# Fourier mixer of a diffusion trunk: half of the channel rows, and an output weight folded on chip

## What was changed

Only the Fourier mixers of layers 1 and 3 change in what they compute. The channel table keeps, per group, 129 cosine and 127 sine columns (256 columns instead of 512). Cosine rows are even in the channel index and sine rows odd, so the 256 outputs of a group are sums and differences of 128 pairs; instead of forming them, the kernel folds the output weight: the host reorders its rows, and VectorE makes sums and differences of row pairs in a float32 buffer WF and writes them into the ring as bf16. The cosine column 128 takes a place of its own: its four rows (EB) go by a small DMA to partition 0 of FB. Step two uses one table (cosine or sine) per output row tile. The projection of block 0 alternates with step two of block 1, that of block 1 with step two of block 2. PD2 holds one 256-position table instead of one of 512. CS is loaded once at the start of the program, PD1 and the first half of WF during the last part of the MLP before. For that, the hidden activations are laid out block by block. Step one's copies go to ScalarE up to tile 5.

```diff
-    cs256 = din("cs256", [128, 2, 512], BF16)
+    cs256 = din("cs256", [128, 2, 256], BF16)
+    DMA("sp", CS[:], cs256[:, :, :], [], [bCS])
...
+    def oproj(l, b, IN, bIN, li):
+        for dc in range(KC):
+            slv, bs_ = pre_wout[l][dc // 4]
+            bk, bb = next_bank()
+            for kc in range(KC):
+                MM(bk[:], slv[:, kc, (dc % 4) * 128:(dc % 4 + 1) * 128], IN[:, kc, blk(b)], kc == 0, kc == KC - 1,
+                   [bs_, bIN[kc][b]], [bb])
+            zstep(bk, bb, l, 2, dc, b)
+            ln_push(b, dc, PTT)
+            ln_sums(keep=3)
+            drive(background, 1 if dc < 4 else 2)
+            yield
+        background.append(ln_parts(li, b, 0))
...
+    def odd_pre(l, j, b):
+        if b == 0:
...
+            for t in range(2):
+                DMA("sp", PD1[t], pd1[t], [], [bPD1[t]])
+        elif b == 1:
...
+            DMA("sp", WF.rearrange("p k n -> p (k n)"), w_out_c[j, 0], [], [bWF])
...
+        def fold_w(h):
+            sv, bs_ = sls[h]
+            w1v, w2v = WF[:, 0::2, :], WF[:, 1::2, :]
+            STT(sv[:, 0::2, :], w2v, NOT0[:, 0:1], w1v, ALU.mult, ALU.add, [bWF, bNOT0], [bs_])
+            STT(sv[:, 1::2, :], w1v, NOT0[:, 0:1], w2v, ALU.mult, ALU.subtract, [bWF, bNOT0], [bs_])
+            if h == 0:
+                DMA("sp", WF.rearrange("p k n -> p (k n)"), w_out_c[j, 1], [], [bWF])
+            else:
+                DMA("sp", PD2.rearrange("p c s n -> p (c s n)"), pd2.rearrange("p c s n -> p (c s n)"), [], [bWF])
...
-        def step1(t, ys):
+        def step1(t, both):
             b = t // 4
-            for g in range(4):
+            for g0 in range(0, 4, 2):
                 bk, bb = next_bank()
-                MM(bk[:], HB[:, 2 * g, t * 128:(t + 1) * 128], CS[:, 0, :], True, False, [bHB[2 * g][b], bCS], [bb])
-                MM(bk[:], HB[:, 2 * g + 1, t * 128:(t + 1) * 128], CS[:, 1, :], False, True, [bHB[2 * g + 1][b], bCS], [bb])
-                if alt():
-                    ACOPY(Y[:, ys, g, :], bk[:], [bb], [bY[ys]])
+                for g in (g0, g0 + 1):
+                    gs = slice((g - g0) * 256, (g - g0 + 1) * 256)
+                    for kk in range(2):
+                        MM(bk[:, gs], HB[:, 2 * g + kk, t * 128:(t + 1) * 128], CS[:, kk, :], kk == 0, kk == 1,
+                           [bHB[2 * g + kk][b], bCS], [bb])
+                yv = Y[:, t, g0:g0 + 2, :].rearrange("p g n -> p (g n)")
+                if both and alt():
+                    VCOPY(yv, bk[:], [bb], [bY[t]])
                 else:
-                    VCOPY(Y[:, ys, g, :], bk[:], [bb], [bY[ys]])
+                    ACOPY(yv, bk[:], [bb], [bY[t]])
+
+        def step2(b, both):
...
+            for i in range(9):
+                bk, bb = next_bank()
+                if i == 0:
+                    ko, m, c = None, 4, 0
+                else:
+                    ko, m, c = i - 1, 128, (i - 1) % 2
...
+                if b < 2:
+                    for s_ in range(8):
+                        MM(bk[0:m, :], ysl(s_), PD1[b][:, c, s_, :], s_ == 0, s_ == 7, [bY[s_], bPD1[b]], [bb])
+                else:
+                    for sg in range(2):
+                        for s_ in range(2):
+                            t = 8 + 2 * sg + s_
+                            MM(bk[0:m, sg * 256:(sg + 1) * 256], ysl(t), PD2[:, c, s_, :], s_ == 0, s_ == 1, [bY[t], bWF], [bb])
+                if i == 0:
+                    ACT(EB, bk[0:4, :], AF.Identity, [bb], [bEB], scale=-1.0)
+                elif both and alt():
+                    VCOPY(FB[:, ko, blk(b)], bk[:], [bb], [bFB[ko][b]])
+                else:
+                    ACOPY(FB[:, ko, blk(b)], bk[:], [bb], [bFB[ko][b]])
+                yield
+            DMA("sp", FB[0:1, 1::2, blk(b)], EB, [bEB], [bFB[k][b] for k in range(1, KC, 2)])
 
         for t in range(8):
-            step1(t, t)
-            drive(background, 2)
-            trickle(1)
+            step1(t, t > 5)
+            drive(background, 1)
+        make_g2b2(0, l, 3, 2 * l)
+        for i, _ in enumerate(step2(0, True)):
+            drive(background, 1)
+            if i == 1:
+                fold_w(0)
+            if i == 6:
+                fold_w(1)
+            if i > 4:
+                trickle(1)
         drain_background()
...
-        for t in range(8, 12):
-            step1(t, t - 8)
...
+        run_interleaved([step2(1, False), oproj(l, 0, FB, bFB, 2 * l)])
         for t in range(8, 12):
+            step1(t, False)
+        run_interleaved([step2(2, False), oproj(l, 1, FB, bFB, 2 * l)])
+        run_all(oproj(l, 2, FB, bFB, 2 * l))
```

More of the change, by code:

```diff
@@ L211, in build_program @@
     pd1 = din("pd1", [2, 128, 2, 8, 512], BF16)
-    pd2 = din("pd2", [128, 2, 4, 512], BF16)
-    cs256 = din("cs256", [128, 2, 512], BF16)
+    pd2 = din("pd2", [128, 2, 2, 256], BF16)
+    cs256 = din("cs256", [128, 2, 256], BF16)
     w_ada = din("w_ada", [4, 12, 128, 4096])
@@ L246, in build_program @@
     SMALL = sb("SMALL", [128, 160])
+    CS = sb("CS", [128, 2, 256], BF16)
+    NOT0 = sb("NOT0", [128, 1])
     banks = [es.enter_context(nc.psum_tensor("pb%d" % i, [128, 512], F32)) for i in range(8)]
@@ L363, in build_program @@
     MIX0 = 0
-    HID = BIG[:, :].bitcast(BF16).rearrange("p (f t) -> p f t", f=FC)
+    HID = BIG[:, :].bitcast(BF16).rearrange("p (b f t) -> p b f t", b=NB, f=FC)
     bHID = [[Buf("HID%d_%d" % (f, b)) for b in range(NB)] for f in range(FC)]
@@ L374, in build_program @@
     P.add("dve", lambda e: e.memset(ST[:], 0.0), [], [bST])
+    bCS = Buf("CS"); bNOT0 = Buf("NOT0")
+    P.add("dve", lambda e: e.memset(NOT0[:], 1.0), [], [bNOT0])
+    P.add("dve", lambda e: e.memset(NOT0[0:1, :], 0.0), [bNOT0], [bNOT0])
     DMA("sp", PT[:], params[:, :], [], [bPT])
     DMA("sp", CF[:], cfd[:, :], [], [bCF])
+    DMA("sp", CS[:], cs256[:, :, :], [], [bCS])
     for kc in range(KC):
@@ L542, in load_wout, with load_w1pre @@
         pre_wout[l] = sls
[L544 to L547, removed]
+    def load_w1pre(l):
         w1pre[l] = []
@@ L553, in out_proj_and_ln, with run_all @@
             w1pre[l].append((slv, bs_))
[L555 to L569, removed]
+    def oproj(l, b, IN, bIN, li):
[11 more added lines that the diff above has]
+        background.append(ln_parts(li, b, 0))
+    def run_all(g_):
+        for _ in g_:
+            pass
     def run_interleaved(gens):
@@ L846, in even_mixer @@
         make_g2b2(0, l, 3, 2 * l)
-        out_proj_and_ln(l, w_out_ab[j], YAB, bYAB, 2 * l, 0)
+        load_w1pre(l)
+        for b in range(NB):
+            run_all(oproj(l, b, YAB, bYAB, 2 * l))
+    oddb = {}
+    def odd_pre(l, j, b):
+        if b == 0:
+            PD1 = [bigb(t * 4096, 4096).rearrange("p (c s n) -> p c s n", c=2, s=8) for t in range(2)]
+            bPD1 = [fenced_pe("PD1a"), fenced_pe("PD1b")]
+            oddb[l] = {"PD1": PD1, "bPD1": bPD1}
+            for t in range(2):
+                DMA("sp", PD1[t], pd1[t], [], [bPD1[t]])
+        elif b == 1:
+            WF = bigf(8192, 4096).rearrange("p (k n) -> p k n", k=8)
+            bWF = fenced_pe("WF")
+            oddb[l]["WF"] = (WF, bWF)
+            DMA("sp", WF.rearrange("p k n -> p (k n)"), w_out_c[j, 0], [], [bWF])
@@ L849, in odd_mixer @@
     def odd_mixer(l, j):
-        o = MIX0
+        PD1, bPD1 = oddb[l]["PD1"], oddb[l]["bPD1"]
+        WF, bWF = oddb[l]["WF"]
+        PD2 = bigb(8192, 512).rearrange("p (c s n) -> p c s n", c=2, s=2)
+        o = 8192 + 4096
         FB = bigb(o, 6144).rearrange("p (k t) -> p k t", k=8); o += 6144
-        Y = bigb(o, 8192).rearrange("p (s g n) -> p s g n", s=8, g=4); o += 8192
-        PD1 = bigb(o, 4096).rearrange("p (c s n) -> p c s n", c=2, s=8); o += 4096
-        PD2 = bigb(o, 2048).rearrange("p (c s n) -> p c s n", c=2, s=4); o += 2048
@@ L855, in odd_mixer @@
-        CS = bigb(o, 512).rearrange("p (k n) -> p k n", k=2); o += 512
+        Y = bigb(o, 6144).rearrange("p (s g n) -> p s g n", s=NT, g=4); o += 6144
         assert o <= 24576
         bFB = [[fenced_pe("FB%d_%d" % (k, b)) for b in range(NB)] for k in range(KC)]
[L858 to L861, removed]
+        bY = [fenced_pe("Y%d" % s) for s in range(NT)]
@@ L862, in odd_mixer @@
         st["slot"] = 0
[L863 to L866, removed]
-        def step1(t, ys):
+        sls = []
+        for h in range(2):
+            sl, bs_ = next_slot()
+            sls.append((sl.rearrange("p (k n) -> p k n", k=8), bs_))
+        pre_wout[l] = sls
+        load_w1pre(l)
+        def fold_w(h):
[7 more added lines that the diff above has]
+                DMA("sp", PD2.rearrange("p c s n -> p (c s n)"), pd2.rearrange("p c s n -> p (c s n)"), [], [bWF])
@@ L879, in odd_mixer @@
-        for t in range(8):
-            step1(t, t)
-            drive(background, 2)
-            trickle(1)
-        drain_background()
[L884 to L900, removed]
+                for g in (g0, g0 + 1):
[3 more added lines that the diff above has]
```

(57 more changed lines are left out.)

## The program it belongs to

```python
def fourier_mixer(h):
    # real part of the 2-D DFT over (positions, group channels), per channel group
    B_, S = h.shape[:2]
    hg = h.astype(jnp.float32).reshape(B_, S, FNET_GROUPS, FNET_GROUP_DIM)   # 4 groups of 256
    f = jnp.fft.fft2(hg, axes=(1, 3), norm='ortho').real
    return f.reshape(B_, S, D_MODEL).astype(h.dtype)

# in run_trunk, for every layer l
    h = x * (1 + sc1) + sh1
    ...
        mix = fourier_mixer(h) @ w_out_c[j]
    x = layer_norm(DEEPNORM_ALPHA * x + g1 * mix, ln_g[l, 0], ln_b[l, 0])
    h = x * (1 + sc2) + sh2
    f = jnp.square(jax.nn.relu(h @ ffn_w1[l])) @ ffn_w2[l]
    x = layer_norm(DEEPNORM_ALPHA * x + g2 * f, ln_g[l, 1], ln_b[l, 1])
```

## The kernel as it stood

| what | before |
|---|---|
| median of 3 runs (lowest to highest) | 2371.32 us (2368.83 to 2412.82) |
| profiled execution, its span on the slowest core | 2368.04 us, 2366.5 us |
| spans of the 8 cores | 2341.6 to 2366.5 us |
| TensorE matmul busy | 2050.8 us, 87% of the span |
| VectorE busy | 1146.7 us, 48% |
| ScalarE busy | 771.4 us, 33% |
| GpSimd busy | 177.3 us, 7% |
| chain that ended last: TensorE, VectorE, issue, DMA, ScalarE | 71%, 12%, 8%, 5%, 3% |

### Its profile

One profiled execution on the slowest core, in us unless ns is written; L12 is line 12 of the kernel. 1 busy time (PEld: TensorE's weight loads), 2 busy tenths in 40 slices (PEclk: granted clock), 3 DMA queues, 4 the chain that ended last, 5 costly groups with the idle time before them and its releaser, 6 DMA issues.

```text
span 2366.5 us, 26989 instructions; the slowest of 8 cores (2341.6 to 2366.5 us)
## 1 busy us (share of the span) xinstructions
PE 2050.8 (87%) x11224; PEld 978.0 (41%) x11432; DVE 1146.7 (48%) x1685; ACT 771.4 (33%) x1167; POOL 177.3 (7%) x222
## 2 busy tenths in 40 slices
PE   1356989999979989999974688999999898999996
PEld 0122544444433444444431244444444344444443
DVE  0478675422352465422377876553126426643236
ACT  1576353320121253320138834433003224432000
POOL 0000220000000220000000004000000013000000
PEclk9778989999999989999987788999999898999998
DMA  9651115544140115555140111565543111222312
GB/s 198 117 91 37 36 37 107 107 91 88 36 129 1 36 36 107 98 89 99 36 80 0 28 25 33 92 103 93 95 71 76 54 37 36 46 46 53 54 18 108
DMA packets 25139, 161.16 MB, mean 68 GB/s; under 512 B 2868, under 2 KB 3252, under 8 KB 7864
## 3 DMA queue, kind: packets, MB, share of 16 engines
q0 software_dynamic: 19008, 135.54, 32.4%
q1 hardware_dynamic: 6008, 23.88, 2.8%
HBM read 288.60 MB, written 6.34 MB: 125 GB/s over the span
## 4 chain that ended last, share of the span: by engine, by line
PE 71%; DVE 12%; issue 8%; DMA 5%; ACT 3%; POOL 0%; another core or an unknown queue 0%; SPq 0%; DVEq 0%; POOLq 0%; ACTq 0%
PE pb L313 69%; DVE XS L331 4%; DVE BIG L346 2%; DMA XS<-xin 2%; ACT BIG L322 2%; DVE BIG L331 1%; DVE BIG L722 1%; DMA RING<-ffn_w 1%; DVE XS L346 1%; PE pb L316 1%; DMA RING<-w_ada 1%; PE pb L319 1%; DVE XS L337 1%; DVE BIG L328 1%; DMA BIG<-cs 1%
## 5 line engine op out<-in xcount | busy, mean ns | idle before, releaser
L313 PE MATMUL pb<-HB,RING 128*128 128x512 bf16 x3563 | 828.0, 392 | 46.8 <-ACT HB L322 13.8
L313 PE MATMUL pb<-BIG,RING 128*128 128x512 bf16 x3741 | 848.6, 382 | 9.7 <-DVE LNS L346 2.6
L313 PEld LDWEIGHTS pb<-HB,RING 128*128 128x128 bf16 x3648 | 363.7, 101 | 491.4 <-issue 64.2
L313 PEld LDWEIGHTS pb<-BIG,RING 128*128 128x128 bf16 x3840 | 367.8, 98 | 428.1 <-issue 10.4
L346 DVE SCALAR_TENSOR_TENSOR BIG<-pb,BIG 128x512 bf16<-128x512 f32 x384 | 265.4, 691 | 354.1 <-ACT BIG L322 341.4
L322 ACT ACTIVATE BIG<-pb 128x512 bf16<-128x512 f32 (+1 forms) x432 | 256.3, 597 | 505.6 <-PE pb L313 458.6
L346 DVE SCALAR_TENSOR_TENSOR XS<-pb,MOD,XS 128x512 f32<-128x512 f32 x192 | 143.6, 749 | 524.8 <-PE pb L313 524.8
L322 ACT ACTIVATE HB<-XS 128x512 bf16<-128x512 f32 x192 | 121.0, 630 | 710.6 <-DVE XS L346 710.5
L331 DVE TENSOR_TENSOR XS<-XS,pb 128x1024 f32<-128x1024 f32 x192 | 231.7, 1216 | 5.9 <-PE pb L319 2.4
L313 PE MATMUL pb<-BIG 128*128 128x512 bf16 (+2 forms) x582 | 130.6, 375 | 111.7 <-ACT BIG L325 100.4
L322 ACT ACTIVATE HB<-XS,B2T,G2T 128x512 bf16<-128x512 f32 x168 | 127.0, 803 | 41.0 <-DVE XS L331 41.0
(11 more groups left out here) (75 smaller groups left out, 946.4 us busy)
## 6 DMA issues: line engine op xcount, KB each, us to landing
RING<-ffn_w POOLq DMA_DIRECT2D x64, 1024.0 KB, 8.4
RING<-w_ada POOLq DMA_DIRECT2D x48, 1024.0 KB, 13.5
RING<-w_in_ab POOLq DMA_DIRECT2D x8, 1024.0 KB, 9.3
XS<-xin SPq DMA_DIRECT2D x8, 768.0 KB, 43.8
yout<-XS SPq DMA_DIRECT2D x12, 512.0 KB, 3.3
RING<-w_out_ab POOLq DMA_DIRECT2D x4, 1024.0 KB, 8.2
RING<-w_out_c POOLq DMA_DIRECT2D x4, 1024.0 KB, 10.2
BIG<-pd SPq DMA_DIRECT2D x2, 2048.0 KB, 12.5
```

What stands on the lines that cost most here:

```text
L313: P.add("pe", lambda e: e.matmul(out, lhsT=lhsT, rhs=rhs, start=start, stop=stop), reads, writes)
```

## A guess before measuring

TensorE was taken to set the pace after the channel products, other engines before. Per layer 10 + 18 + 24 + 12 - 6 = 58 us, about 116 for both: 2371 - 116 = 2255 us, range 2222 to 2295.

## On the chip

Run time went down by 4.0%.

The changed kernel takes 0.9597 of the time of the kernel before, 95% interval 0.9569 to 0.9625: about 2274 us against 2370 us, some 96 us less. In two of its four runs one half of the chip ran at a lower TensorE clock (2334.82 and 2386.69 us); all comparisons here use the runs that were not disturbed (2273.07 and 2275.71 us).

The account below looks back on a forecast made before the run.

Parts of the forecast that it names:

- Table wait, 10 us per layer: Before step one of each mixer, TensorE's wait for the channel table goes with early loading, saving 10 us per layer.
- Step one, 18 us: Channel products, with half the columns and 16 copies instead of 32, fall from 31 to 13 us, saving 18 per layer.
- Step two of the first two blocks, 24 us: Sums over positions for two blocks fall from 256 to 144 matmuls, 56 to 32 us, saving 24 per layer.
- Last block, 12 us: The last block before the output projection falls from 21.5 to about 9 us of matmuls, saving 12 per layer.
- Interleaving hides most, and I charge 6 us: Added folds, second weight half and row transfers in the mixer are mostly hidden, costing 6 us per layer.
- the fold's length: Each of four folds on VectorE was put at roughly 2.5 us.
- The way to end slower: Waits hold TensorE at half clock throughout the mixer: 177 plus 23 us against 185, about 2400 us; slower given 0.02.

## Review

### Why the prediction was right, and where its terms were off

The forecast was 2255 us, 116 us less than before, in a range of 2222 to 2295; measured were about 2274 us, 96 us less. Direction and mechanism held: TensorE's matmul count is what the gain hangs on. The costs beside it were sized too low. In what follows, step one is the channel products and step two the sums over positions; the folds are VectorE's sums and differences of the weight's rows; the row transfer is the small transfer of cosine column 128; and the alternation is that of one block's output projection with the next block's step two.

**The main cause is the matmuls that the half table removes.** With the tables loaded late and no alternation, as in the kernel before, the new arithmetic took 2286.0 us; the same kernel with every product of the two Fourier steps issued twice took 2362.9 us, 0.998 of the kernel before. So in that order of work 77 us hang on the count of products alone. Nearly all lies in step two, which before was 55 us per layer of back-to-back matmuls for the first two blocks: from the first product of step two to the first projection, last block included, the old order took 82 us on the median core with the doubled products and 44.7 us with the single count, while step one took 20 to 24 us and 19 to 20 us. The 5 us between the doubled kernel and the kernel before hold half as many copies in step one, the folds, the row transfers and a later table, which no run separates. In the order of the changed kernel the doubled products cost 61 us, not 77: part of them filled waits that this order has (the hole behind the folds fell from 4.24 to 0.79 us, the waits for the row transfers from 8.5 to 5.1 us).

**The order of work gave 12 us net, and most of that lies in how the old order was rebuilt.** Early tables and ScalarE copies, without the alternation, brought the kernel from 2286.0 to 2255.8 us, 30 us. Adding the alternation took it to 2274, so that 16 to 18 us were lost again. Of the 30 us, 19 are the wait for the channel table (medians of 7.2 us in layer 1 and 12.2 in layer 3 with late tables, none with early ones), where the kernel before had 4.2 and 3.1 us. In the rebuilt order the table was asked for only 4.4 us after TensorE's last matmul, behind LayerNorm passes on VectorE, which in the kernel before it did not wait for. By this estimate (two layers of 4.4 us) some 9 of the 12 us are no gain over the kernel before, and the order as a whole is worth little. That the alternation costs is shown by one run, whose interval for the ratio touches that of the changed kernel (at 0.9569), and by the mixers' median lengths (116.3 and 114.5 us without it, 121.0 and 123.7 with it); its exact size is not.

Point by point:

- *Table wait, 10 us per layer: too high.* On the slowest core it was 10.68 us in layer 1 and 2.99 in layer 3, and across the cores its median was 4.2 and 3.1 us. One core's one layer was taken for both.
- *Step one, 18 us: right in size, but part of it moved.* 31.25 us became 14.4 in layer 1, 34.4 became 14.4 in layer 3. Half the copies, with the order kept, made it 19 to 20 us, and doubling its products there left it at 20 to 24, so the copies set its length more than the matmuls. The last 5 us came with the new order, which drives less LayerNorm work during step one; the stretch from step two to the first projection, without the alternation, is 3 us longer for it (47.6 against 44.7 us).
- *Step two of the first two blocks, 24 us: it gave 16, with the folds in it.* Where it runs undivided, 55.25 us became 38.9. The rest went into step two of block 0, which took 25.0 us for what would be 15.6 us of matmuls, at a granted clock of 0.86, with a hole of 4.24 us behind the folds. Without the folds it took 18.5 us.
- *Last block, 12 us: right.* 21.7 us became 9.0 without alternation.
- *"Interleaving hides most, and I charge 6 us": this is the step that failed.* Leaving out the folds gained 17 us in all, over 8 per layer, and leaving out the alternation gained 16 to 18, again some 8 per layer. So the charge was about 17 us per layer. The forecast had the fold's length right (2.35 us each, 2.5 estimated), and the 8.5 us transfer of the second weight half made VectorE wait for 0.21 us only; it missed that a 4.7 us pair of folds in VectorE's queue holds up the LayerNorm pass whose PSUM bank TensorE needs next. That pass stands behind the folds only because the new order moved LayerNorm work out of step one: with the old driving, the same folds left TensorE an unbroken row of 137 matmuls.
- With the measured sizes, the two layers give 13.7 us of table wait, 37 of step one, 48 and 25 of step two (before the folds), less 17 for the folds and some 17 for the alternation: about 90 us, beside 92.5 us between the two profiled spans. Folds and alternation were left out one at a time, and the stages come from different cores, so the closeness is no proof. That the kernel without the alternation took 2255.8 us, the forecast's own number, is in part luck: the forecast's table wait was 6 us too long over the two layers, and the folds left their hole of 4.24 us there too.

**Interleaving did not hide the row transfer, it exposed it.** The four rows of cosine column 128 go to partition 0 by a 4 KB transfer, which waits for the block's last copy. When projections alternate with step two, that copy queues on ScalarE behind LayerNorm writes, the first of which waits for VectorE; its matmuls had ended by 773.3 us, the copy starts at 777.92 and lands at 778.5, and the transfer adds 1.71 us, while TensorE stands for 6.81 in all. Leaving the transfer out altogether kept 3.6 us of that wait. In the mixers' median lengths it gained 11 of the 14 us that the alternation costs there; in the kernel's time, where its interval overlaps that of the changed kernel, 6 us. Where step two of all blocks came before all projections, no core waited for it at all. The Trainium skill ("Perfetto Trace Analysis", section "Optimization Strategy") says that interleaving stretches whose most-contended engine differs may improve performance. That condition does not hold here, and no run tests the advice: both stages are limited by TensorE (28.29 of the first 30 us of the alternating stretch busy), and alternating them made the kernel slower, 2274 against 2255.8 us. The Trainium skill ("DMA: Bandwidth & Descriptors", section "Anatomy of one DMA") gives a fixed cost of about 2 us for a transfer on GpSimd's path. No run here shows that path for so small a transfer; the row transfers go by another queue, and took 1.71 and 2.35 us, near that figure.

**The way to end slower did not come about.** It had TensorE at half clock all through the mixer, and 200 us for it against 185 before; the mixer before measured 174 us on the slowest core in layer 1, so by its own terms the loss would have been larger still. Step one has a granted clock of 0.76 (0.77 before), but lasts 14 us, step two of block 0 has 0.86, and the first 30 us of the alternating stretch after it 1.00.

### What to carry to other kernels

Here, removing matmuls paid nearly in full only in stretches that were unbroken rows of matmuls; where copies set the pace, fewer copies were the gain. A saving on the bottleneck that is bought with work on other engines should be charged by what stands behind that work in the same engine's queue, and not by its length. When a stage ends in a small dependent transfer, put independent work between its last copy and its first reader; interleaving two stages can take just that away. When an experiment puts an old order back, see in its trace that it waits for no more than the old kernel did.

### What the runs had not been expected to show

- With the tables loaded late, the same 128 KB table ahead of the same larger tables landed 2.0 to 3.6 us after it was asked for in layer 1 and 6.6 to 8.9 us in layer 3. No run says why.
- In the changed order, doubling step one's products (64 to 128 of 256 columns) lengthened it from 14.4 to 17.5 us only, where 64 more would take 7.3 us at the 0.114 us of an unbroken row (3.66 us for 32).
- The fold reads float32 and writes bf16 over 128x2048 in 2.35 us, and the first pair of them cost TensorE 4.24 us of standing, since a LayerNorm pass over PSUM waited behind them. The second pair left no such hole.
